# Dropping two unused masks and starting all large SBUF buffers at multiples of 128 bytes

### Which function is being tuned?

```python
def first_block(x, ...):
    h = retention_layer(x, ...)                 # x @ w_in, chunked retention, gate, @ w_out
    h = per_layer_embedding(h, ...)             # h + sigmoid(norm(h) @ w_gate) * (p @ w_emb)
    shared = nsa_shared_kv(h, ...)              # keys, values, compressed blocks
    h = nsa_layer(h, ..., *shared)              # compressed + selected + window attention
    h = per_layer_embedding(h, ...)
    return rmsnorm(h, final_norm)

def second_block(x, meta_tokens, ...):
    h = concatenate([meta, x])                  # 272 rows
    proj = rmsnorm_2(h, w) @ w_in
    h = h + concatenate([gated_deltanet, forgetting_attention]) @ w_out
    h = h + swiglu(rmsnorm_2(h, w), w_gate, w_up, w_down)
    return rmsnorm_2(h, final_norm_w)[:, 16:]
```

### Which lines change?

`tab` loses the two mask tables TB_STRICT and TB_INCL, 128 columns each, which nothing reads, and its width is rounded up to a multiple of 64 columns: 1,455 columns become 1,216. The buffer of `par` grows from 188 to 192 columns, and its load still fills 188. Before, the buffers from `h` on began 64 bytes past a multiple of 128; now each of them begins at a multiple of 128. The buffers ahead of `tab` stay where they were. No instruction is added or dropped.

```diff
-TB_ID, TB_CAUSAL, TB_CMP, TB_ROW, TB_STRICT, TB_INCL, TB_LEVEL = 0, 128, 256, 286, 288, 416, 544
+TB_ID, TB_CAUSAL, TB_CMP, TB_ROW, TB_LEVEL = 0, 128, 256, 286, 288
 TB_ONE = TB_LEVEL + 128 * len(LEVELS)
-NTAB = TB_ONE + 15
+NTAB = -(-(TB_ONE + 15) // 64) * 64
...
-    t[:, TB_STRICT:TB_STRICT + P] = np.where(i[None] < i[:, None], 0.0, -NEG)
-    t[:, TB_INCL:TB_INCL + P] = np.where(i[None] >= i[:, None], 0.0, NEG)
...
         tab = sb("tab", NTAB)
-        par = sb("par", NPARAM)
+        par = sb("par", -(-NPARAM // 64) * 64)
         h = sb("h", TT * D)
...
-            act.dma_start(par[:, :], params).then_inc(sem("par_in"), 16)
+            act.dma_start(par[:, 0:NPARAM], params).then_inc(sem("par_in"), 16)
```

### What does the profiler show before the change?

One profiled execution on the slowest core, in us unless ns is written; L12 is line 12 of the kernel. 1 busy time (PEld: TensorE's weight loads), 2 busy tenths in 40 slices (PEclk: granted clock), 3 DMA queues, 4 the chain that ended last, 5 costly groups with the idle time before them and its releaser, 6 DMA issues.

```text
span 1020.8 us, 15770 instructions
## 1 busy us (share of the span) xinstructions
PE 994.0 (97%) x6364; PEld 866.0 (85%) x6364; DVE 620.7 (61%) x884; ACT 472.7 (46%) x818; POOL 113.1 (11%) x117
## 2 busy tenths in 40 slices
PE   8999999999999999999999999999999899999996
PEld 7988777879989999997778789877877799999885
DVE  4964456558865654756544669965642566666542
ACT  6334545457445533545533676634332454443432
POOL 1000122000400001012300023121200001111000
PEclk9999999999999999999999999989996999999999
DMA  8735444544556742330035435311110355555551
GB/s 293 289 125 206 138 151 165 182 172 146 206 203 216 280 165 83 125 129 38 1 127 203 165 129 178 131 60 42 42 42 1 117 193 173 199 178 194 170 202 42
DMA packets 23372, 150.55 MB, mean 147 GB/s; under 512 B 3548, under 2 KB 3832, under 8 KB 5896
## 3 DMA queue, kind: packets, MB, share of 16 engines
q1 hardware_dynamic: 22960, 149.39, 42.1%
q10 hardware_dynamic: 344, 0.18, 0.1%
HBM read 148.50 MB, written 1.05 MB: 147 GB/s over the span
## 4 chain that ended last, share of the span: by engine, by line
PE 88%; DVE 6%; ACT 1%; DMA 1%; issue 1%; SPq 1%; POOL 0%; ACTq 0%; POOLq 0%; DVEq 0%
PE psum L677 85%; DVE ring_parts L1874 2%; DMA ring<-in_weights 1%; DVE R L2158 1%; PE psum L756 1%; PE psum L1071 1%; ACT high_parts L1479 1%; PE psum L1368 0%; ACT R L1486 0%; DVE R L2221 0%; PE psum L1077 0%; PE psum L1239 0%; SPq L618 0%; POOL small L2415 0%; PE psum L1200 0%
## 5 line engine op out<-in xcount | busy, mean ns | idle before, releaser
L1874 DVE TENSOR_TENSOR ring_parts<-ring,high_parts 128x1024 fp32r<-128x1024 f32 (+1 forms) x272 | 332.8, 1264 | 166.5 <-ACT high_parts L1479 165.6
L1479 ACT CAST high_parts<-ring 128x1024 fp32r<-128x1024 f32 x268 | 267.3, 1048 | 213.7 <-PE psum L677 166.1
L677 PE MATMUL psum<-xT_parts,high_parts 128*128 128x256 f32 (+1 forms) x960 | 218.3, 286 | 1.5 <-DVE ring_parts L1874 1.0
L677 PE MATMUL psum<-xT_parts,ring_parts 128*128 128x256 f32 (+1 forms) x672 | 193.0, 287 | 0.0
L677 PE MATMUL psum<-high_parts,R_parts 128*128 128x512 f32 (+1 forms) x592 | 177.1, 374 | 4.0 <-DVE R_parts L2327 1.8
L677 PE MATMUL psum<-high_parts,xT_parts 128*128 128x512 f32 (+1 forms) x528 | 174.0, 406 | 2.0 <-DVE xT_parts L519 2.0
L677 PEld LDWEIGHTS psum<-xT_parts,high_parts 128*128 128x128 f32 x960 | 163.9, 190 | 3.0 <-DVE ring_parts L1874 1.7
L677 PE MATMUL psum<-R_parts,high_parts 128*128 128x256 f32 x832 | 160.6, 281 | 0.0
L677 PEld LDWEIGHTS psum<-R_parts,high_parts 128*128 128x128 f32 x832 | 131.6, 188 | 0.0
L677 PEld LDWEIGHTS psum<-xT_parts,ring_parts 128*128 128x128 f32 x672 | 127.5, 190 | 0.1
L677 PEld LDWEIGHTS psum<-high_parts,R_parts 128*128 128x128 f32 (+1 forms) x592 | 105.0, 179 | 24.6 <-issue 3.3
(11 more groups left out here) (297 smaller groups left out, 1093.0 us busy)
## 6 DMA issues: line engine op xcount, KB each, us to landing
ring<-in_weights SPq DMA_DIRECT2D x136, 1024.0 KB, 4.8
h<-in_x SPq DMA_DIRECT2D x4, 256.0 KB, 4.3
ring<-in_weights SPq DMA_DIRECT2D x4, 256.0 KB, 5.9
G<-in_gains SPq DMA_DIRECT2D x2, 512.0 KB, 7.6
out<-xn SPq DMA_DIRECT2D x2, 512.0 KB, 3.1
R<-in_ret_tabs SPq DMA_DIRECT2D x1, 768.0 KB, 11.7
tab<-in_tabs SPq DMA_DIRECT2D x1, 663.5 KB, 6.1
G<-in_p_t SPq DMA_DIRECT2D x1, 512.0 KB, 7.0
```

What stands on the lines that cost most here:

```text
L677: return pe.matmul(out, lhsT, rhs, start=first, stop=last, skip_group_check=True)
L1479: act.copy(as_r(hi), value).then_inc(sem("units_high"), 1)
L1874: return dve.tensor_tensor(as_r(value), value, value_of(hi), ALU.subtract)
```

### What were the times without the change?

| | |
|---|---|
| median of 3 runs | 1022.68 us (1018.86 to 1023.31) |
| profiled execution | 1022.64 us, span 1020.8 us, granted TensorE clock 0.985 |
| busy: PE, PE weight loads, DVE, ACT, POOL | 97%, 85%, 61%, 46%, 11% |
| chain that ended last | PE 88%, DVE 6%, ACT 1%, DMA 1%, issue 1%, SyncE's queue 1% |
| matmuls that stream xT (256 or 272 columns) | 640 + 512 + 320 + 160 |
| matmuls that stream R (256 columns) | 832 + 352 |
| matmuls that stream PTb (256 columns) | 256 |

### What was predicted before the run?

TensorE was taken to bound the stretches where most moved buffers are read. Matmul alignment gave 0 to 2 us off 1,022.68 and the shorter load next to nothing: 1,021.5 us predicted, range 1,015 to 1,026.

### Did it help?

Change in run time: +0.28%.

With more runs of both kernels the one before takes 1024.07 us and the changed one 1026.76 us (medians of 22 runs each): slower, with a ratio of 1.0028 (95% interval 1.0015 to 1.0040), so by 1.5 to 4.1 us. That is within the half per cent, but on the other side of what was forecast, and 0.76 us above the range. The forecast started from 1022.68 us, the median of the three runs known then; more runs put the kernel before 1.4 us higher.

The account below looks back on a forecast made before the run.

Parts of the forecast that it names:

- TensorE bounds the stretches: Where most moved buffers are read, TensorE streams without a gap: 121.81 us over 1,036 matmuls, 28.66 us over 240.
- the masks and the shorter load: Second table load, between weight units: 663.5 to 544 KB, about 1.1 us of its 6.1, next to none reaching the end.
- the sign of the matmul's price: Matmuls streaming xT, R and PTb: alignment could only give time back, 6.1 us at most, counted as 0 to 2.
- the 2 ns: 256 columns out of shifted R take 281 ns, out of aligned high 279; address explains at most this difference.
- the test inside the old layout: xT k-rows start by turns 0 and 64 bytes past 128; steps of 0.36 and 0.35 us, so about no effect.
- the 3,072 that the prediction priced: All matmuls that stream xT, R and PTb, at 2 ns each: 6.1 us at most.
- The prediction's rival: VectorE and ScalarE gain a few per cent at 600 to 830 us, matmuls 2 ns: near 1,014 us; over 0.5% faster, 0.2.

### Why was the prediction wrong?

**The main cause.** The kernel became 0.28% slower (1.5 to 4.1 us) because moving R to a multiple of 128 bytes put the activations that the SwiGLU projections stream at the same place modulo 256 bytes as the weights that they are multiplied with (the stationary operand). A piece of 1,036 matmuls then takes 120.0 ns a matmul in place of 117.6, 124.27 us in place of 121.81, at full granted clock and without a gap. With these activations alone laid 64 bytes lower the step was 117.8 ns again and the kernel took 1023.51 us, 1.0004 of before (0.9989 to 1.0020). It is no clash with VectorE or ScalarE, which work on the weights' buffers at the same time: in the 138 steps of this piece, in each profile, in and around which neither is busy, the mean is 120.0 ns after and 117.2 before.

**Right: TensorE bounds the stretches, so a start address matters mainly by the price of a matmul.** That is where the layout moved time, up and down: +2.46 us in the SwiGLU, +0.63 in the sparse-attention projections, +0.29 in the head steps beside them (pieces of 276, 126, 126 and 114 matmuls: +0.04, +0.08, +0.09, +0.08), and -0.10, -0.30, -0.39 and -0.56 in the four pieces where R is the stationary operand. The sum is +2.03 us, inside the 1.5 to 4.1 measured.

**Right: the masks and the shorter load are worth next to nothing.** With the masks kept and only the starts moved, the kernel took 1026.48 us, and its long pieces were those of the whole change within 0.04 us. The saving on the load itself was mis-sized: the prediction took 1.1 us off its 6.1 in proportion to the bytes, and it landed after 5.9. (The new table also has 17 columns of filler, not the one that the prediction names; its 544 KB are right.)

**Wrong: the sign of the matmul's price.** This is the step that failed. The prediction compared 281 ns for R streamed from 64 bytes past a multiple of 128 with 279 ns for weights streamed from a multiple, and took the 2 ns as the most that alignment could give back, so its sum ran from 0 to 2 us off and held no term by which a matmul could become dearer. In the SwiGLU the price rose by 2.4 ns. The step treats a start address as a property of one operand. The two groups differed in both: one streamed R against weights, the other weights against R (and only 60 stationary columns); that 2 ns is near the size of what came is luck. With every buffer shifted by 64 bytes, so that nothing large was aligned to 128 bytes, the SwiGLU still took 124.28 us: the start by itself has no price, the distance to the other operand has.

**Wrong: the test inside the old layout.** The prediction looked for an effect of the start along the rows of xT, read steps of 0.36 and 0.35 us for three matmuls as even, and concluded that there was none. A row of xT is 1,088 bytes, 64 more than a multiple of 256, so four rows in turn stand at four places modulo 256. The starts that the trace holds in whole nanoseconds show that they are not even. The two steps that it read are 350 and 360 ns, which the timeline's hundredths of a microsecond turn into 0.36 and 0.35. In the piece of 240 matmuls the four rows take 354, 352, 356 and 358 ns, over and over, and after the change 352, 356, 358 and 354, the same cycle moved on by one row. So the effect was there, up to 2 ns a matmul between the rows. The sum of the four is 1,420 ns in both kernels: by this cycle the 1,632 matmuls that stream xT, over half of the 3,072 that the prediction priced, neither gain nor lose by a shift of 64 bytes. The rows of R and PTb that are streamed in the projections are 1,024 bytes and all stand at one place; there the price moved.

**Missed: the other operand.** The prediction put the matmuls that stream weights against a stationary R at nothing, without a reason. They gained: 60.14 us for the last 264 in place of 60.70. With the masks out and R shifted to 64 bytes above the weights they cost 61.85 us, and that kernel, although its buffers stood 64 bytes past a multiple of 128 just as before, took 1.0059 of the time (1.0037 to 1.0081).

**Not borne out: VectorE and ScalarE.** The prediction's rival was that the serial work of VectorE and ScalarE between 600 and 830 us gains a few per cent from aligned rows. The chain's operations on VectorE kept their lengths, after and then before, and so did ScalarE's (four on R took 0.74 us in both):

```profile
673.72 3.21 DVE R L2219
...
677.27 0.44 DVE R L2221
...
678.49 0.60 DVE PTb L2291
```

```profile
672.60 3.21 DVE R L2221
...
676.15 0.44 DVE R L2223
...
677.37 0.60 DVE PTb L2293
```

**Open.** Why distance 0 is the worst when activations stream, and the best of the three distances tried when weights stream, is not explained; the runs give prices, not a mechanism. The DMA of the weights went on in all these stretches (181 to 185 GB/s in the SwiGLU), and no run took it away. Where the granted clock falls between 600 and 830 us differs from profile to profile and is worth 1.5 us a time; whether the layout has any part in that was not tested.

### What carries over to other kernels?

An "aligned" buffer is not a faster one as such: in a stream of matmuls look at where the streamed rows stand against the stationary ones modulo 256 bytes, and try a filler of 32 to 128 bytes for one operand. Rows of 1,088 bytes, 64 more than a multiple of 256, pass through four places anyway, and the shift by 64 bytes changed nothing in their sum. It is a matter of 2 ns in 118 here, and one shift that helps a stage can cost more in another where the roles are exchanged (+1.15 us in the last piece, by 64 bytes the other way), so place each stage's operand by itself. Read such effects from a long gapless piece of the chain divided by its count, or from starts in whole nanoseconds over many rows, not from a rounded timeline or from an instruction's own duration.

### What did the runs show of the hardware?

- The step of 256-column float32r matmuls, R streamed against weights loaded: 120.0 ns at distance 0 modulo 256, 118.3 at 32 bytes below, 117.6 to 117.8 at 64 below or above, 118.6 at 128 below. Rows of 1,088 bytes repeat their steps every four rows, that is, after a multiple of 256 bytes; their mean is 118.3 ns.
- The pieces with 512 weight columns streamed against R loaded, as 264 matmuls: 60.14 us at distance 0 (227.8 ns each), 60.70 with R 64 below (229.9), 61.85 with R 64 above (234.3). The order is another one than for the streamed R, and the sign of the distance matters.
- The Trainium skill, "SBUF — State Buffer", section "SBUF: two separate sides", says that on the engines' side only the port pair that VectorE and GpSimd share causes contention, and that TensorE never waits on anyone; the table in "A bandwidth-pool intuition that's wrong" gives the load of weights a read port of its own. That the place of TensorE's two operands against each other changes the step by 2% (120.0 against 117.6 ns) is not in these sections; here the measurement decides.
- The Trainium skill, "SBUF — State Buffer", section "Operand start alignment", gives the multiples at which an operand may start, and says that it speaks of legality and not of speed. The runs add the speed for one case: with the distances kept, all large starts at 64 bytes past a multiple of 128 and all on one gave 124.28 and 124.27 us for the SwiGLU piece.
